# Keys, token rows and query weights moved to other places in a mixer and expert kernel on eight cores

## The diff under test

Six things are edited.

1. PE: `retention_keys(1)` stands right behind line 1015, ahead of the wait for `g_u`. The small products of the gates go to free halves of banks 7 and 6 in place of banks 3 and 2, and the wait for `qp_lo` stands ahead of them. The wait for `d_pre` stands ahead of the last score tile, not behind it.
2. DVE: the low halves of the token rows, five subtractions, come from POOL, behind the four `low_qp`. `turn_keys(1)` stands ahead of the score weighting.
3. POOL: `split_low(1)` follows `split_low(0)` directly.
4. ACT: the fourth `high_qp` stands ahead of the exponential of `own_rows`.
5. SP: pair 0's query weights stay; pair 2's go to the first half of `wv` when the mLSTM values are made, pair 1's to slots 10 to 13 of the later `rows` place when the weighted sums are made, pair 3's to the second half of `wv`. The ring serves no query weights any more. POOL waits ahead of its sixth gather for the use of pair 1's blocks.
6. SP, at the start: the gain row goes ahead of the first token tile, and head 0's key block ahead of the constants.

```diff
-FIRST = range(B_PQ, B_PQ + 4)
-FINAL = range(FIRST.stop + RING, B_END)
-FIRST_SLOT = 14
+PQ_SLOT = [14, 10]
...
+        def query_place(i):
+
+            return pq_early[i][:, :, :] if i < 2 else wv[:, (i - 2) * MH:(i - 1) * MH, :]
...
+            sp.dma_start(gain_row[:, :], gain1_in).then_inc(first_loaded, 16)
             load_tokens(KT - 1)
-            sp.dma_start(gain_row[:, :], gain1_in).then_inc(first_loaded, 16)
...
+            load_block(B_KR[0])
             sp.dma_start(consts[:, :], consts_in).then_inc(const_loaded, 16)
             sp.dma_start(gconst[:, :], gate_consts).then_inc(const_loaded, 16)
-            for b in range(B_KR[0], B_KR_LAST):
+            for b in range(B_KM, B_KR_LAST):
...
+            def load_queries(i):
+                for n in range(4):
+                    sp.dma_start(query_place(i)[:, n, :], w_blocks[B_PQ + 4 * i + n, :, :]).then_inc(pq_loaded[i], 16)
+
             sp.wait_ge(den_done, 1)
             sp.wait_ge(pr_lo, 2)
-            for n, b in enumerate(FIRST):
-                sp.dma_start(pq_first[:, n, :], w_blocks[b, :, :]).then_inc(pq_loaded, 16)
+            load_queries(0)
+            sp.wait_ge(w_used, blocks_used(B_V + MH - 1))
+            load_queries(2)
+            sp.wait_ge(pa_done, 2 * (KD // 2))
+            load_queries(1)
             sp.wait_ge(w_used, blocks_used(B_WO - 1))
-            for n, b in enumerate(FINAL):
-                sp.dma_start(pq_final[:, n, :], w_blocks[b, :, :]).then_inc(final_loaded, 16)
-            for b in range(FIRST.stop, FINAL.start):
-                load_block(b)
+            load_queries(3)
...
             split_low(0)
-            for n, t in enumerate(NORM_OF):
...
-                nc.gpsimd.tensor_tensor(low, xf[0:r, t, :], xn_h[0:r, t, :].bitcast(F32), ALU.subtract).then_inc(xn_split, 1)
+            split_low(1)
             pool.wait_ge(const_loaded, 32)
             nc.gpsimd.tensor_copy(ones_r[:, :], consts[:, C_ONE:C_ONE + P]).then_inc(ones_ready, 1)
-            split_low(1)
...
+                if 2 * n == PQ_SLOT[1]:
+                    pool.wait_ge(w_used, blocks_used(B_PQ + 7))
...
+            for n, t in enumerate(NORM_OF):
+                r = ROWS[t]
+                dve.wait_ge(xn_hi, n + 1)
+                low_rows = xn_h[THIRD_ROWS, t, :] if t == 0 else xn_l[:, t, :]
+                nc.vector.tensor_tensor(low_rows, xf[0:r, t, :], xn_h[0:r, t, :].bitcast(F32), ALU.subtract).then_inc(xn_split, 1)
...
+            turn_keys(1)
...
-            for h in range(1, RH):
+            for h in range(2, RH):
                 turn_keys(h)
...
+            retention_keys(1)
+
             pe.wait_ge(g_u, 1)
             pe.wait_ge(const_loaded, 32)
+            pe.wait_ge(qp_lo, 4)
...
-            pe.wait_ge(qp_lo, 4)
             for t in S_ORDER:
+                if t == 0:
+                    pe.wait_ge(d_pre, 1)
...
-            pe.wait_ge(d_pre, 1)
-            retention_keys(1)
+            retention_keys(2)
             retention_scores(0)
-            retention_keys(2)
             retention_scores(1)
```

More of the change, by code:

```diff
@@ L117, in ring_use @@
         return b - NH
-    return b - NH - len(FIRST) if FIRST.stop <= b < FINAL.start else None
+    return None
 RINGED = [b for b in range(B_END) if ring_use(b) is not None]
@@ L181, in mixer_peer_kernel @@
             rows = sb("rows", [P, GRING, 2, D], scope=region)
-        with ExitStack() as region:
-            sb("before_first", [P, FIRST_SLOT, D], scope=region)
-            pq_first = sb("pq_first", [P, len(FIRST), D], scope=region)
+        pq_early = []
+        for i, slot in enumerate(PQ_SLOT):
+            with ExitStack() as region:
+                sb(f"before_pq{i}", [P, slot, D], scope=region)
+                pq_early.append(sb(f"pq{i}", [P, 4, D], scope=region))
         sb("row_place", [P, 2 * KT * D + max(4 * TOK + 5 * KT * HQ, (KT + 2) * D + 3 * KD * G_ROWS)])
@@ L241, in mixer_peer_kernel @@
         ident_ready, gain_spread = sem("ident_ready"), sem("gain_spread")
-        pq_loaded, q_rows_ready, q_tr = (sem(n) for n in ("pq_loaded", "q_rows_ready", "q_tr"))
+        pq_loaded = [sem(f"pq_loaded{i}") for i in range(PAIRS)]
+        q_rows_ready, q_tr = sem("q_rows_ready"), sem("q_tr")
         wv_loaded = [sem(f"wv_loaded{g}") for g in range(2)]
@@ L396, in _ @@
             split_low(0)
-            for n, t in enumerate(NORM_OF):
-                r = ROWS[t]
-                pool.wait_ge(xn_hi, n + 1)
-                if n >= 1:
-                    pool.wait_ge(xn_split, n)
-                low = xn_h[THIRD_ROWS, t, :] if t == 0 else xn_l[:, t, :]
-                nc.gpsimd.tensor_tensor(low, xf[0:r, t, :], xn_h[0:r, t, :].bitcast(F32), ALU.subtract).then_inc(xn_split, 1)
+            split_low(1)
             pool.wait_ge(const_loaded, 32)
             nc.gpsimd.tensor_copy(ones_r[:, :], consts[:, C_ONE:C_ONE + P]).then_inc(ones_ready, 1)
-            split_low(1)
             pool.wait_ge(d_exp, 2)
@@ L502, in _ @@
             split_high(1)
-            for b in range(3):
+            for b in range(4):
                 high_qp(b)
@@ L731, in _ @@
                 r = ROWS[t]
-                last = nc.vector.tensor_tensor(per_head(prob[0:r, t, :]), per_head(ps[0:r, 2, 0:HQ]),
+                last = nc.vector.tensor_tensor(per_head(prob[0:r, t, :]), per_head(ps[0:r, 6, 0:HQ]),
                                                u_col[0:r, t, :].unsqueeze(2).broadcast_to([r, MH, NQ]), ALU.subtract)
@@ L930, in block_of @@
                     return wv[:, b - B_V, :]
-                if b in FIRST:
-                    pe.wait_ge(pq_loaded, 16 * len(FIRST))
-                    return pq_first[:, b - FIRST.start, :]
-                if b in FINAL:
-                    pe.wait_ge(final_loaded, 16 * len(FINAL))
-                    return pq_final[:, b - FINAL.start, :]
+                if b >= B_PQ:
+                    i, part = divmod(b - B_PQ, 4)
+                    pe.wait_ge(pq_loaded[i], 64)
+                    return query_place(i)[:, part, :]
                 pe.wait_ge(w_loaded[n % RING], 16 * (n // RING + 1))
```

17 lines of the change are left out of this document (8 added, 9 removed).

## What the kernel has to compute

```python
def mixer_sublayer(h, ...):
    a = rmsnorm(h, norm_w)
    mq, mk, mv, mo, rq, rk, rv, rg, gates = split(a @ w_in)
    h_m = mlstm_heads(mq, mk, mv, i_pre, f_pre)     # scan over log-sigmoid gates, masked scores
    ret = retention_heads(rotary(rq), rotary(rk), rv)
    ...
    return y @ w_out

def peer_ffn(x, w_query, sub_keys, w_down, w_up):
    q = (xb @ w_query).reshape(TB, 8, 2, 128)
    s = einsum('thpd,pnd->thpn', q, sub_keys)       # then top 16 of 128 in both halves,
    ...                                             # top 16 of the 256 sums, softmax
    act = gelu(einsum('thkd,td->thk', w_down[eidx], xb))
    return einsum('thk,thkd->td', gate * act, w_up[eidx])
```

## The kernel as it stood

| | |
|---|---|
| median of 3 runs | 373.07 us (372.81 to 373.97) |
| the profiled execution's own time | 374.58 us |
| its span, slowest core (core 1) | 372.5 us |
| spans of the eight cores | 368.0 to 372.5 us |
| PE busy | 265.8 us, 71% |
| DVE busy | 186.5 us, 50% |
| ACT, POOL busy | 102.0 us (27%), 93.8 us (25%) |
| DMA | 102.03 MB, mean 274 GB/s |
| of it by the gathers' queue | 67.11 MB |

### Profiler output for the unedited kernel

The page is one execution under the profiler, slowest core; times in us unless marked ns, Lnnn a source line. Parts: engine busy times, 40 slices in busy tenths (PEclk is TensorE's granted clock), DMA queues, the critical chain, the costliest instruction groups (busy, mean ns, idle before and its releaser), DMA issues.

```text
span 372.5 us, 3772 instructions; the slowest of 8 cores (368.0 to 372.5 us)
## 1 busy us (share of the span) xinstructions
PE 265.8 (71%) x1394; PEld 141.1 (38%) x1394; DVE 186.5 (50%) x415; ACT 102.0 (27%) x255; POOL 93.8 (25%) x83
## 2 busy tenths in 40 slices
PE   4998939999999998968746661745653554666663
PEld 1538939999499992544200000100101000010100
DVE  0755898173371202387934349733379433333342
ACT  4557402030041212412622223322223222121223
POOL 1006943020000000170363332453231632332000
PEclk9999966999999999969985556575555965555556
DMA  7999306801599917999999999999999999999971
GB/s 201 316 322 330 136 0 180 273 1 58 166 300 322 355 73 209 301 340 338 342 335 340 345 341 318 334 333 347 343 321 358 331 336 338 338 337 338 343 289 28
DMA packets 19469, 102.03 MB, mean 274 GB/s; under 512 B 2261, under 2 KB 2517, under 8 KB 11258
## 3 DMA queue, kind: packets, MB, share of 16 engines
q0 software_dynamic: 9216, 67.11, 52.9%
q1 hardware_dynamic: 10154, 34.54, 29.3%
q10 hardware_dynamic: 80, 0.13, 0.1%
HBM read 101.51 MB, written 0.26 MB: 273 GB/s over the span
## 4 chain that ended last, share of the span: by engine, by line
DMA 47%; PE 32%; DVE 10%; ACT 4%; issue 2%; SPq 2%; POOL 2%; POOLq 0%; DVEq 0%
DMA rows<-in_w_experts,eidx 43%; PE ps L922 16%; DMA raw<-in_w_blocks 4%; PE ps L1206 3%; DVE rows L885 3%; PE ps L945 2%; PE ps L1096 2%; PE ps L1137 2%; POOL rows L424 2%; PE ps L1050 1%; SPq L324 1%; PE ps L986 1%; ACT xn_h L463 1%; PE ps L1165 1%; PE ps L1031 1%
## 5 line engine op out<-in xcount | busy, mean ns | idle before, releaser
L1206 PE MATMUL ps<-rows,diag 128*64 128x512 f32 x256 | 107.7, 946 | 80.1 <-ACT diag L601 78.7
L885 DVE SCALAR_TENSOR_TENSOR rows<-rows,hg 128x1024 f32<-128x1024 f32 x64 | 77.8, 1226 | 87.4 <-DMA rows<-in_w_experts,eidx 87.4
L424 POOL DMA_INDIRECT rows<-in_w_experts,eidx x64 | 67.7, 1058 | 190.1 <-PE ps L1206 110.5
L1206 PEld LDWEIGHTS ps<-rows,diag 128*64 128x64 f32 x256 | 18.1, 187 | 169.1 <-ACT diag L601 164.0
L596 ACT ACTIVATE acts<-dots,rstd 128x1 f32<-128x1 f32 x64 | 18.8, 294 | 126.3 <-DVE rows L885 126.2
L601 ACT ACTIVATE diag<-gmask,acts 128x64 f32<-128x64 f32 x64 | 22.2, 348 | 2.1
L386 POOL TENSOR_TENSOR wk_l<-raw,wk_h 128x1024 fp32r<-128x1024 f32 x4 | 10.5, 2616 | 45.8 <-ACT wk_h L470 45.8
L922 PE MATMUL ps<-xt_h,wk_h 128*128 128x272 f32 x64 | 18.7, 292 | 1.1 <-POOL wk_l L386 1.1
L922 PE MATMUL ps<-xt_h,wk_l 128*128 128x272 f32 x64 | 18.5, 289 | 0.0
L922 PE MATMUL ps<-xt_l,wk_h 128*128 128x272 f32 x64 | 18.4, 287 | 0.0
L945 PE MATMUL ps<-raw,xq 128*64 128x512 f32 x64 | 17.2, 667 | 0.9 <-DMA raw<-in_w_blocks 0.9
(11 more groups left out here) (213 smaller groups left out, 425.9 us busy)
## 6 DMA issues: line engine op xcount, KB each, us to landing
raw<-in_w_blocks SPq DMA_DIRECT2D x40, 512.0 KB, 12.3
wv<-in_w_blocks SPq DMA_DIRECT2D x8, 512.0 KB, 9.7
xf<-in_x_keys SPq DMA_DIRECT2D x4, 512.0 KB, 8.9
pq_first<-in_w_blocks SPq DMA_DIRECT2D x4, 512.0 KB, 12.4
pq_final<-in_w_blocks SPq DMA_DIRECT2D x4, 512.0 KB, 7.4
rows<-in_w_experts,eidx POOLq DMA_INDIRECT x64, 23.2
ret<-in_ret SPq DMA_DIRECT2D x1, 640.0 KB, 5.1
rope<-in_rope SPq DMA_DIRECT2D x1, 544.0 KB, 14.5
```

Of the source, the lines that this page charges most:

```text
L424: nc.gpsimd.indirect_dma_start(out=rows[:, n % GRING, :, :].rearrange("p a d -> p (a d)"), out_offset=None, in_=w_experts, in_offset=bass. ...
L885: nc.vector.scalar_tensor_tensor(rows[:, n % GRING, 0, :], rows[:, n % GRING, 0, :], 1.0, hg[:, :], ALU.mult, ALU.mult, accum_out=dots[:, ...
L1206: ins = nc.tensor.matmul(column_tile(6, half), diag[:, n % DRING, :], rows[:, n % GRING, 1, half * 512:(half + 1) * 512], start=False, sto ...
```

## Expected

Three stages in a row were taken to bound the kernel: gate chain, PE, the gathers' bytes. Savings of 11.1 us ahead of the first gather and 4.2 in the gathers, 15.3, took 373.07 to 357.8 us, range 354.5 to 363.5.

## Measured

The kernel now needs 2.6% less time.

The changed kernel takes 0.974 of the time of the kernel before, interval 0.971 to 0.976, from its runs of 362.76 and 364.66 us; on the median before, 373.07, that is 363.3 us. The prediction said 357.8, within 354.5 to 363.5; the sign and the range held, the point was 5.5 us too fast. The profiled execution took 362.76 us.

The account below looks back on a forecast made before the run.

Parts of the forecast that it names:

- Keys into the pause, 6.4: PE's 6.41 us idle behind the gate chain: head 1's retention keys move there from behind the scores, saving 6.4 us.
- Clock, 4.4: PE after the filled pause: gate products and first scores run at the full clock level, saving 4.4 us, lower bound none.
- rival C: PE: the pause is filled but the small products let the clock fall; 362.2 us, chance 0.07.
- Gate chain 0, token rows 0: DVE: the chain ends by 49 us, `qp_lo` by 51.4, and the added token rows stay hidden; cost 0 each.
- Rival B: DVE, with 6.2 us more work, comes 3 us later and PE waits for it; 360.8 us, chance 0.10.
- Start, +0.3: First loads: gain row and head 0's key block issued earlier, saving 0.3 us, between -0.7 and +1.1.
- PE's stage: Everything on PE up to the first gather: shorter by 6.4 + 4.4 + 0.3 = 11.1 us, first gather at 145.9.
- Weights out of the stretch, 4.2: Gathers' stretch: 6.3 us of query weight bytes go, less a 2.1 us ramp of the empty queue, saving 4.2 us.
- rival A: The gathers' stretch does not shorten: ramp and a queue running dry eat the 6.3 us; 362.0 us, chance 0.17.
- Sixth gather, 0: Sixth gather's wait for pair 1's query products: they are done before it is due, cost 0.
- The median: Measured time: the median of the runs lies 1.5 us below the profiled execution.
- Rivals D and E: D: head 1's `wk_l` late, pause unfilled, 364.5 us, chance 0.04. E: clock falls under longer dense PE work, 383.5, 0.03.

Follow-up runs that it names:

- r7: The change with the token rows' low halves back on POOL behind both `wk_l`, the second keys staying in the pause; 375.8 us.
- r1: The change run again, unaltered, on another chip; 366.4 us, ratio 0.970 to the kernel before.
- r3: The change with the query weights placed and loaded as in the kernel before; 367.7 us, ratio 0.972 to the kernel before.
- r6: The change with pair 3's four query weight blocks loaded only when the first expert is found, just ahead of the first gather; 370.7 us.
- r12: The change run a third time, unaltered, on the chip of r11; 362.5 us, ratio 0.971 to the kernel before.
- r5: The change with the eight products that spread the gates' rows issued twice; 369.7 us.
- r11: The change with the 8 products that spread the gates' rows made 4, each of 128 columns; 361.9 us, ratio 0.970 to the kernel before.
- r10: The change with the row of small gate products behind the first score tile instead of ahead of it; 363.0 us, ratio 0.970 to the kernel before.
- r8: The change with the two edits to the order of loads at the start undone; 374.4 us, with cores 0 and 1 counted.

## Review

### Why the prediction came out as it did

- **Keys into the pause, 6.4.** The size was about right, 6.1 to 6.3: the keys run from 46.38 to 52.65, and 6.09 us behind the scores are gone. r7 shows whose gain it is: the keys' move brings it only together with the rows' move off POOL. The prediction had this as the condition of the term (its gate chain of 4.2 us of hold-ups instead of 8) and named its absence as a cost of up to 2.8. In r7, with the rows on POOL behind both `wk_l`, the cost is 9.7, all of PE's gain: three more operations and a copy are held up, PE stands 6.18 us, and the clock falls.
- **Clock, 4.4: the first failed step.** "PE comes from work at the full level, so I let it stay there" is wrong behind this row of small products. It was the lower bound and rival C, and a clock of 0.50 between 46 and 140 us stood among the signs of being wrong. On four cores 1.5 us of the 4.4 were lost; on the others C did not happen. The mean is 0.8, but the time is the slowest core's, and in the change, r1, r3, r6 and r12 the core whose first gather comes last is one that fell. r5 and r11 (dose) and r10 (place) show the cause to be the small products.
- **Gate chain 0, token rows 0.** Right: `qp_lo` 2.4 us early, one hold-up where two were allowed, the scores done at 68.2 on cores whose clock stayed up (68.1 was forecast), DVE ready ahead of the weighting and of the later keys. Rival B did not come.
- **Start, +0.3.** 0.2 by the first keys on the slowest core; r8 can't tell it from nothing.
- **PE's stage** gave 9.3 of 11.1; on the four cores that kept the clock the first gather is at 144.9 on the mean, 10.7 ahead of before's mean.
- **Weights out of the stretch, 4.2: the second failed step.** The bytes were right for the slowest core (2.1 MB) and 1.6 MB on the mean. The mis-sized term is the ramp: 2.1 forecast, 2.6 measured on the mean and 3.9 on the slowest core (2 us at nothing and 2 at 25 GB/s in place of 338), and behind it a second loss that the sum did not hold, 1.3 us at about 300 GB/s. So the stretch took 204.2 us, where 200 to 203 was to show it. The queue did not run dry (busy 0.99 from the 8th to the 20th us, 0.96 and more on the slowest core up to the 28th), so rival A's mechanism, a gap ahead of the tenth gather, is not what happened; A's number was half right. 1.9 us came between the slowest cores, 1.4 between the means.
- **Sixth gather, 0.** Right: it goes out 0.27 us behind the fifth.
- **The median.** I took the runs 1.5 us below the profiled execution, as before's were. The change's 363.3 lies 0.5 above its own. That is 2.0 of the 5.5 us; the clock is 1.5, the stretch 2.3, and 0.3 more in PE's stage is set off by 0.6 gained behind the last landing.
- **Rivals D and E.** PE had no wait for the second keys, and the granted clock is 1.00 over the 71.6 us from 76 on, with eight cores at work. But the 13/16 of the clock that stands behind E in the prediction does occur: in the traces of r5 and r8 cores 0 and 1 show 0.81 from 100 to 145 us, while cores 2 and 3, on the same die and at the same work, show 1.00. Whether the longer dense stretch makes this more frequent, these runs don't tell.

On the lock between DVE and GpSimd, r7 shows which of the two waits, which the prediction left open. Beside each of POOL's pieces, which took 2.7 to 3.3 us, one DVE operation of the chain stood for 2.0 to 2.1 us: four with all inputs in SBUF, and the copy L708. The four operations of L716, which read PSUM, took the same 2.48 us beside a piece of POOL's as without one. The Trainium skill ("SBUF — State Buffer", "SBUF: two separate sides") has the loser block for the whole instruction; by that rule, the trace agrees: L705 ends 0.6 us behind POOL's piece (50.18 and 49.61), about its own 0.71.

The first bytes behind the first gather's issue come after 1.75 us on four cores of the change and after 2.5 to 3.25 on the four others. The Trainium skill ("DMA: Bandwidth & Descriptors", "Latency and other measured facts") gives about 1 us for the first byte of a transfer that GpSimd issues; the measurement, of an indirect gather, is about two to three times that, and decides.

### What to carry to other kernels

When a wait is to be filled with other work, ask first what makes the wait as long as it is: here the work to be moved onto a busy engine (DVE) freed a chain on that same engine, and the fill without it was worth nothing as the waits stood (about 2.5 us by an estimate, had the wait for `qp_lo` stayed). Price the clock by every row of light products in the new order, not only by pauses, and take the slowest core's odds; here making such a row shorter helped, and moving or spreading it did not. Bytes taken out from under a saturated stretch pay less than their time, since they had been covering its start.

### What was not expected of the hardware

- The granted clock fell to the low level for 3.4 us behind 2.2 us of 4-row products with PE never idle: on 4 of 8 cores in three executions on three chips, another four each time, and on 3 and 5 in r6 and r3 with the same row; on all 8 with 32 products for 16; on none with 8 of twice the columns.
- Going between 4-row and 128-row products costs 0.33 us a round; a 4-row product of 128 columns takes 0.14 us, one of 64 columns 0.115.
- In every traced execution without weights under the first gathers, and in r6 with few, the gathers run at 297 to 315 GB/s (means of the cores) from the 8th to the 20th us, with the DMA engines busy, and at 332 to 338 with the weights as before. Why was not found.
- In an empty queue the second core of a pair (0 and 1, 2 and 3, ...) waits longer for its first bytes than the first, 2.25 to 3.25 us against 1.75, when its gather goes out over 0.5 us later.
